# Differential scores from stacked fp32r parts instead of 32-row fp32 slices

## The chip, the cores and the metric

The kernel runs on one core of a Trainium2 chip. The metric is the device time of one execution in microseconds; three runs of the kernel before give 2672.38, 2677.52 and 2679.13, median 2677.52. TensorE is PE in the rows, VectorE is DVE, ScalarE is ACT, GpSimd is POOL; SyncE (SP) issues the weight transfers.

## What is computed

Two layers of a backbone over 512 latent tokens and 256 context tokens of width 1024. Each layer has one input projection, four branches (retention, gated linear attention, grouped-query attention, differential attention), a gated merge, an output projection and a gated convolutional MLP. The change is in the differential branch:

```python
def diff_branch(zl, zc, q_norm, k_norm, lam_vecs, subln, layer_idx, rope, need_ctx):
    ...
    q = rms_norm(qk_maps(z['dif_q']), q_norm)     # 4 heads x 2 maps, 32 numbers each
    k = rms_norm(qk_maps(z['dif_k']), k_norm)
    ...                                           # latent tokens: rotated by their place in the grid
    s = jnp.einsum('bkgqd,bksd->bkgqs', qi, k) * scale     # 128 queries at a time, 768 keys
    p = jax.nn.softmax(s, axis=-1)
    o = jnp.einsum('bkgqs,bksv->bkgqv', p, v)
    ...
    o = o[:, 0] - lam * o[:, 1]                   # the second map is subtracted from the first
```

Latent queries attend to 512 latent and 256 context keys, context queries (layer 0 only) to the 256 context keys. All is float32.

## The kernel before

Every engine has its program written out by hand, and semaphores named by keys tie them together: `at(key)` is the semaphore and count to wait for, `up(name, key)` what an instruction raises. Nothing is scheduled by a planner; the order in the file is the order on the engine. Only `gate_plan` deals out the gate projections' parts (`gate_part`, 12 fp32r matmuls of 512 or of 256 columns) among the steps of the branches, as filler for PE. The large products take both operands as a leading part and a rest in fp32r and add three products (`product`, lines 537 to 539; the token projections, lines 581 to 583).

The differential branch keeps features in `q[:, n]`: n = 0 and 1 are queries, 2 and 3 keys, tiles of 128 rows with two heads of two maps each, 32 rows a map. The keys come first (`feature_order` is 2, 3, 0, 1). DVE normalises the keys (`normalise`) and rotates each tile (`turn`, lines 2130 to 2133, after PE's `rotate`, line 733). In the order of PE stand: four feature projections, the token projection of the values (`token_projection`), the transposes of the branch before (`turn_outputs`), the rotation of the last query, then gate parts, then `softmax`.

`softmax` has one step for each query tile t and head h: 24 in layer 0, of which the last 8 are the context's with 256 columns, and 16 in layer 1. In a step PE computes the scores of the next step for both maps (`scores`, line 827: two matmuls of 512 and two of 256 columns, fp32, 32 rows each), its gate parts (`among`), the transposes of this step's weights (847) and in every second step the value products (743). The scores of map 0 lie in banks 0 and 1, those of map 1 in banks 2 and 3, and `room` makes PE wait until ACT's exponentials (1679) have read the ones before. DVE has for each step two maxima (2215) and their scaling (2216), and the difference of the two maps (2244 to 2246); in its order the difference of step n stands ahead of the maxima of step n+1. Once per query tile it normalises outputs (2224 to 2235). POOL splits weights for the products (1354, 1357) as halves come free.

## Time and profile before

| | |
|---|---|
| runs | 2672.38, 2677.52, 2679.13 us |
| profiled execution | 2680.3 us, its span 2678.5 us |
| PE busy | 2558.4 us (96%) |
| DVE, ACT, POOL busy | 1361.4 (51%), 761.3 (28%), 1483.1 (55%) |
| chain that ended last | PE 81%, DVE 9%, POOL 3%, ACT 3%, issue 2% |
| mean granted clock of PE | 0.986 |

Busy time counts instructions alone; a matmul's record overlaps the next one's, since matmuls are pipelined. The chain is followed back from the last instruction, at each step to what released it. A time in the order of time is from the start of the span. "idle before <- x" is what ended an engine's idle time.

### The profile page before, as it was taken

The page shows a single profiled execution, that of the slowest core. Times are in us where ns is not written, and L with a number is a line of the kernel's source. Part 1 is how long each engine was busy: PE and PEld are TensorE (multiplying, and loading weights), DVE is VectorE, ACT ScalarE, POOL GpSimd, SP SyncE. Part 2 cuts the span into 40 slices and gives each one's busy share as a digit, 9 for nine tenths or more (in the row PEclk, how much of TensorE's full clock was granted, in tenths as well). Part 3 has the DMA queues.
Part 4 walks back from the last instruction along what each step waited for, and adds up shares of the span by engine and source line. Part 5 has one row for each costly group of instructions (what it writes and reads, how often), then busy time and mean ns, then how long its engine had stood idle before and what let it go on. Part 6 is the DMA issues. An engine that isn't in the chain of part 4 may idle for free.

```text
span 2678.5 us, 37843 instructions
## 1 busy us (share of the span) xinstructions
PE 2558.4 (96%) x15408; PEld 2120.3 (79%) x15408; DVE 1361.4 (51%) x1877; ACT 761.3 (28%) x1276; POOL 1483.1 (55%) x1375
## 2 busy tenths in 40 slices
PE   5999999999999999999999999999998998999999
PEld 2788878877777888888878888797877777888777
DVE  3632157643577877555564462327754677521231
ACT  4611333432355511111120123133522454111200
POOL 2443457522423627666669436447834445688886
PEclk8999999999999999999999999999999999999999
DMA  7422312312213833444434462212321237333322
GB/s 270 150 74 95 111 56 70 91 45 93 78 51 98 272 110 111 125 121 117 125 102 118 125 216 77 60 48 79 79 60 48 71 122 220 114 100 95 95 85 81
DMA packets 378210, 285.10 MB, mean 106 GB/s; under 512 B 10309, under 2 KB 338729, under 8 KB 377526
## 3 DMA queue, kind: packets, MB, share of 16 engines
q1 hardware_dynamic: 375744, 279.81, 34.9%
q8 instruction: 123, 2.02, 0.3%
q10 hardware_dynamic: 1686, 2.78, 0.3%
q14 instruction: 49, 0.40, 0.0%
q0 software_dynamic: 608, 0.09, 0.0%
HBM read 253.28 MB, written 29.36 MB: 106 GB/s over the span
## 4 chain that ended last, share of the span: by engine, by line
PE 81%; DVE 9%; POOL 3%; ACT 3%; issue 2%; DMA 1%; ACTq 0%; DVEq 0%; SPq 0%; POOLq 0%
PE ps L537 18%; PE ps L538 17%; PE ps L539 17%; PE ps L1203 3%; PE ps L743 3%; PE ps L581 2%; PE ps L582 2%; PE ps L583 2%; PE ps L827 2%; DVE ffl L2485 2%; POOL w_lo L1357 2%; PE ps L847 2%; PE ps L1152 1%; POOL w_hi L1354 1%; PE ps L955 1%
## 5 line engine op out<-in xcount | busy, mean ns | idle before, releaser
L1354 POOL TENSOR_TENSOR w_hi<-ring,tiny 128x512 fp32r<-128x512 f32 x480 | 535.8, 1116 | 987.4 <-PE ps L539 581.8
L537 PE MATMUL ps<-hh,w_hi 128*128 128x512 f32 (+1 forms) x2320 | 844.4, 364 | 9.9 <-DVE hl L2039 9.0
L1357 POOL TENSOR_TENSOR w_lo<-ring,w_hi 128x512 fp32r<-128x512 f32 (+1 forms) x568 | 798.7, 1409 | 83.5 <-ACT w_hi L1560 45.8
L538 PE MATMUL ps<-hl,w_hi 128*128 128x512 f32 (+1 forms) x2320 | 820.8, 354 | 0.0
L539 PE MATMUL ps<-hh,w_lo 128*128 128x512 f32 (+1 forms) x2320 | 819.9, 353 | 0.0
L537 PEld LDWEIGHTS ps<-hh,w_hi 128*128 128x128 f32 x2320 | 443.1, 191 | 103.4 <-issue 27.1
L539 PEld LDWEIGHTS ps<-hh,w_lo 128*128 128x128 f32 x2320 | 442.9, 191 | 61.8
L538 PEld LDWEIGHTS ps<-hl,w_hi 128*128 128x128 f32 x2320 | 444.0, 191 | 56.1 <-issue 1.0
L1679 ACT ACTIVATE arena<-ps,tiny,vec 128x768 f32<-128x768 f32 (+1 forms) x120 | 108.7, 906 | 188.1 <-DVE tiny L2216 188.0
L1851 ACT ACTIVATE arena<-ps,vec 128x768 f32<-128x768 f32 (+1 forms) x44 | 39.1, 888 | 425.2 <-PE ps L539 425.2
L2494 DVE SCALAR_TENSOR_TENSOR arena<-ps,vec,arena 128x511 f32<-128x511 f32 x66 | 43.6, 661 | 221.3 <-ACT arena L1851 220.5
L537 PE MATMUL ps<-ffh,w_hi 128*128 128x512 f32 x352 | 139.7, 397 | 12.9 <-DVE ffl L2485 11.4
L1962 DVE SCALAR_TENSOR_TENSOR rope<-ring,tiny,rope 128x1024 f32<-128x1024 f32 x84 | 145.4, 1772 | 0.9
L581 PE MATMUL ps<-w_hi,hh 128*128 128x256 f32 x448 | 131.1, 293 | 7.5 <-ACT arena L1613 7.4
L539 PE MATMUL ps<-ffh,w_lo 128*128 128x512 f32 x352 | 137.1, 390 | 0.0
L538 PE MATMUL ps<-ffl,w_hi 128*128 128x512 f32 x352 | 137.1, 390 | 0.0
L582 PE MATMUL ps<-w_lo,hh 128*128 128x256 f32 x448 | 128.6, 287 | 0.0
L583 PE MATMUL ps<-w_hi,hl 128*128 128x256 f32 x448 | 128.5, 287 | 0.0
L2215 DVE TENSOR_REDUCE tiny<-ps 128x1 f32<-128x768 f32 (+1 forms) x120 | 101.3, 845 | 52.7 <-PE ps L811 34.2
L1540 ACT ACTIVATE arena<-ps 128x512 f32<-128x512 f32 (+3 forms) x108 | 59.5, 551 | 192.1 <-PE ps L539 189.7
L581 PEld LDWEIGHTS ps<-w_hi,hh 128*128 128x128 f32 x448 | 88.0, 196 | 13.8 <-ACT arena L1613 8.5
L537 PEld LDWEIGHTS ps<-ffh,w_hi 128*128 128x128 f32 x352 | 66.0, 188 | 36.9 <-DVE ffl L2485 15.8
(271 smaller groups left out, 3820.9 us busy)
## 6 DMA issues: line engine op xcount, KB each, us to landing
ring<-in_w_in SPq DMA_DIRECT2D x118, 512.0 KB, 4.0
ring<-in_w_mod SPq DMA_DIRECT2D x96, 512.0 KB, 3.9
ring<-in_w_up SPq DMA_DIRECT2D x88, 512.0 KB, 4.2
ring<-in_w_down SPq DMA_DIRECT2D x48, 512.0 KB, 3.7
ring<-in_w_out SPq DMA_DIRECT2D x32, 512.0 KB, 3.8
logits<-arena SPq DMA_DIRECT2D x32, 384.0 KB, 2.6
arena<-logits SPq DMA_DIRECT2D x32, 384.0 KB, 4.6
ring<-in_w_down SPq DMA_DIRECT2D x24, 384.0 KB, 3.2
```

The source lines that it names most:

```text
L537: pe.matmul(acc, wh[:, offset + k], hi[:, n, x:y], start=n == 0, stop=False)
L538: pe.matmul(acc, wh[:, offset + k], lo[:, n, x:y], start=False, stop=False)
L539: mm = pe.matmul(acc, wl[:, offset + k], hi[:, n, x:y], start=False, stop=n == whole - 1)
L581: pe.matmul(to, hh[:, n, ts], wh[:, :, k], start=n == 0 and bank_begins, stop=False)
L582: pe.matmul(to, hh[:, n, ts], wl[:, :, k], start=False, stop=False)
L583: mm = pe.matmul(to, hl[:, n, ts], wh[:, :, k], start=False, stop=n == KT - 1 and bank_ends)
L743: mm = pe.matmul(psum(("oT", l, b, t))[64 * s:64 * s + 64, P * c:P * c + P], vt, pt[s][:, m], start=m == key_tiles(t)[0], stop=m == NT - 1)
L1354: pool.tensor_tensor(wh[:, 0:count], w, one[:].unsqueeze(2).to_broadcast([P, count, P]), ALU.mult).then_inc(*up("w_lead", ("lead", key, j)))
L1357: pool.tensor_tensor(wl[:, 0:count], w, wh[:, 0:count].bitcast(F32), ALU.subtract).then_inc(*up("w_split", ("split", key, j)))
L1679: act.activation(prob[:, h % 2, m, lo:T], psum(key)[:, lo:T], ACT.Exp, scale=scale, bias=nmx[:, c:c + 1], accum_out=rsum[t % 2][:, 4 * m + ...
L1962: ins = dve.scalar_tensor_tensor(out=mod_sum[:, s], in0=w, scalar=cs[:, s, k:k + 1], in1=mod_sum[:, s], op0=ALU.mult, op1=ALU.add)
L2215: link(dve.tensor_reduce(nmx[:, c:c + 1], acc[:, lo:T], AX, ALU.max))
```

## The change

Ahead of the scores, queries and keys of the differential branch are laid out anew: for each of the 8 pairs of head and map one block of 128 rows for the keys (`K_STACK`), one for the latent queries (`Q_STACK`) and in layer 0 one for the context's queries (`C_STACK`), in fp32r. A block holds the map's 32 rows four times: the keys as leading part, rest, leading part, rest, the queries as leading part twice and rest twice, so that one product over 128 rows adds all four products of parts. The leading part is ACT's copy of the tile to fp32r (`leading_part`), the rest is DVE's subtraction (`resting_part`). The blocks are filled 32 rows at a time by copies (`stack_blocks`): those of leading parts by ACT (`leading_blocks`), those of rests and both of key tile 3 by DVE (`blocks`). They lie in memory that is free by then: the rope table, the feature tiles, parts of the value tiles and of `xT`. The score matmuls are fp32r over 128 rows. PE's rotation of query tile 0 moves from behind the token projection into its middle, and PE waits for the blocks of a head instead of for the last rotated tile.

```diff
@@ -256,6 +256,7 @@
 
         xT = sb("xT", [P, KT, T])
         hh_at = nc.sbuf_base
+        xT_at = hh_at - 4 * KT * T
         hh = sb("hh", [P, KT, T], F32R)
         hl = sb("hl", [P, KT, T], F32R)
         ring = sb("ring", [P, RING, KT, P])
@@ -266,6 +267,7 @@
         arena = sb("arena", [P, AREA])
         small = sb("small", [P, sum(w for _, w in SMALL)])
         rope = sb("rope", [P, 6, LAT])
+        rope_at = nc.sbuf_base - 4 * 6 * LAT
         dist = sb("dist", [P, 7 * P])
         mask = sb("mask", [P, len(LEVELS), P], U8)
         vec = sb("vec", [P, 2 * DEPTH, P])
@@ -389,6 +391,33 @@
         _, prob, pt_s = cut(6 * 256 + 2 * T, 4 * T, 2 * T)
         prob = prob.rearrange("p (b m t) -> p b m t", b=2, m=2)
         pt_s = pt_s.rearrange("p (b t) -> p b t", b=2)
+
+        k_low = nc.alloc_sbuf_tensor_at("k_low", [P, 2, T], F32R, offset=arena_at + 4 * 7 * T)
+        k_high = nc.alloc_sbuf_tensor_at("k_high", [P, 4, T], F32R, offset=arena_at + 4 * 19 * T)
+        k_x = nc.alloc_sbuf_tensor_at("k_x", [P, 2, T], F32R, offset=xT_at + 4 * 6 * T)
+        q_rope = nc.alloc_sbuf_tensor_at("q_rope", [P, 4, LAT], F32R, offset=rope_at)
+        q_low = nc.alloc_sbuf_tensor_at("q_low", [P, 4, LAT], F32R, offset=arena_at)
+        c_low = nc.alloc_sbuf_tensor_at("c_low", [P, 7, CTX], F32R, offset=arena_at + 4 * 4 * LAT)
+        c_high = nc.alloc_sbuf_tensor_at("c_high", [P, CTX], F32R, offset=arena_at + 4 * (scratch0 + 6 * 256 + 2 * T - CTX))
+        K_STACK = [k_high[:, i] for i in range(4)] + [k_low[:, i] for i in range(2)] + [k_x[:, i] for i in range(2)]
+        Q_STACK = [q_rope[:, i] for i in range(4)] + [q_low[:, i] for i in range(4)]
+        C_STACK = [c_low[:, i] for i in range(7)] + [c_high[:]]
+        ROWS_OF = {"k": ("hi", "lo", "hi", "lo"), "q": ("hi", "hi", "lo", "lo"), "c": ("hi", "hi", "lo", "lo")}
+
+        def part_of(n, which):
+
+            i = 0 if which == "hi" else 1
+            return o_flat[:, T * i:T * (i + 1)] if n == 1 else pt_s[:, i] if n == 3 else prob[:, i, 1 - i]
+
+        def stack_blocks(n, kind, which):
+
+            x, y = {"k": (0, T), "q": (0, LAT), "c": (LAT, T)}[kind]
+            stacks = {"k": K_STACK, "q": Q_STACK, "c": C_STACK}[kind]
+            for h in (2 * (n % 2), 2 * (n % 2) + 1):
+                places = [(i, m) for m in range(2) for i in range(4) if ROWS_OF[kind][i] == which]
+                for i, m in places:
+                    row = 64 * (h % 2) + 32 * m
+                    yield h, stacks[2 * h + m][32 * i:32 * i + 32], part_of(n, which)[row:row + 32, x:y], (i, m) == places[-1]
 
         G = {}
         _, bT, el, work, kd1 = cut(6 * 256, 4 * T, 4 * NT, 9 * 512, 512)
@@ -814,17 +843,21 @@
                                 mm.then_inc(*up("pe_full", ("full", key)))
 
                 def scores(t, h):
+                    if t == 0:
+                        for kind in ("k", "q"):
+                            pe.wait_ge(*at(("stack_hi", l, kind, h)))
+                            pe.wait_ge(*at(("stack_lo", l, kind, h)))
+                    if t == TL:
+                        pe.wait_ge(*at(("stack_hi", l, "c", h)))
+                        pe.wait_ge(*at(("stack_lo", l, "c", h)))
                     for m in range(maps):
-                        for s, c in room(("s", l, b, t, h, m), *((0, 1) if (m if b == "dif" else h % 2) == 0 else (2, 3))):
+                        for s, c in room(("s", l, b, t, h, m), *((0, 1) if m == 0 else (2, 3))):
                             pe.wait_ge(s, c)
                     for x, y in (segs(T) if t < TL else [(LAT, T)]):
                         for m in range(maps):
-                            key = ("s", l, b, t, h, m)
-                            if b == "dif":
-                                lo, n, qi, ki = 64 * (h % 2) + 32 * m, 32, h // 2, 2 + h // 2
-                            else:
-                                lo, n, qi, ki = 64 * (h % 2), 64, h // 2, 2 if h // 2 == h % 2 else 3
-                            mm = pe.matmul(psum(key)[:, x:y], q[lo:lo + n, qi, t * P:(t + 1) * P], q[lo:lo + n, ki, x:y],
+                            key, i = ("s", l, b, t, h, m), 2 * h + m
+                            queries = Q_STACK[i][:, t * P:(t + 1) * P] if t < TL else C_STACK[i][:, (t - TL) * P:(t - TL + 1) * P]
+                            mm = pe.matmul(psum(key)[:, x:y], queries, K_STACK[i][:, x:y],
                                            start=True, stop=True)
                             if y == T:
                                 mm.then_inc(*up("pe_full", ("full", key)))
@@ -849,8 +882,8 @@
                         mm.then_inc(*up("pe_values", ("full", key)))
 
                 order = [(t, h) for t in range(NQ[l]) for h in range(4)]
-                pe.wait_ge(*at(("turned", l, b, feature_order(b)[-1])))
                 if b == "gqa":
+                    pe.wait_ge(*at(("turned", l, b, feature_order(b)[-1])))
                     pe.wait_ge(*at(("free", ("swap", l))))
                 ahead = 1 if b == "dif" else 2
                 if b == "gqa":
@@ -1081,14 +1114,15 @@
                             if b == "gqa":
                                 projection(("t", l, b, 0), hh, hl, T, banks())
                             else:
-                                token_projection(l, b, pair, between=(lambda: gate_logits(l, 2)) if b == "gla" else None)
+                                token_projection(l, b, pair, between=(lambda: gate_logits(l, 2)) if b == "gla" else
+                                                 (lambda: rotate(l, "dif", feature_order("dif")[2])) if b == "dif" else None)
                             turned(b, slot)
                             behind(b, slot)
                         if j == 0 and BEFORE.get(b) in ("ret", "gqa"):
                             last_turn_back(l, BEFORE[b])
                         if b in ("gqa", "dif") and 1 <= j <= nf:
                             mean_squares(l, b, feature_order(b)[j - 1])
-                        if b == "dif" and lag <= j < nf + lag - 1:
+                        if b == "dif" and lag <= j < nf:
                             rotate(l, b, feature_order(b)[j - lag])
                     for pair in token_pairs(b)[lag // 2:] if b != "gla" else ():
                         token_projection(l, b, pair)
@@ -1624,6 +1658,27 @@
                     ins = halves_out(l, b, n, column)
                 ins.then_inc(*up("queries", ("turnable", l, b, n)))
 
+            def leading_part(l, n):
+
+                act.wait_ge(*at(("turned", l, "dif", n)))
+                if n == feature_order("dif")[0]:
+                    act.wait_ge(*at(("pv", l, "gqa", NQ[l] - 1, 3)))
+                if n == 0:
+                    act.wait_ge(*at(("lo", l, 2)))
+                    act.wait_ge(*at(("stack_hi", l, "k", 1)))
+                w = W[l] if is_q("dif", n) else T
+                act.activation(part_of(n, "hi")[:, 0:w].bitcast(F32R), q[:, n, 0:w], ACT.Copy).then_inc(*up("hi_ready", ("hi", l, n)))
+
+            def leading_blocks(l, n, kind):
+
+                act.wait_ge(*at(("hi", l, n)))
+                if n == 1:
+                    act.wait_ge(*at(("lo", l, n)))
+                for h, dst, src, ends in stack_blocks(n, kind, "hi"):
+                    ins = act.activation(dst, src, ACT.Copy)
+                    if ends:
+                        ins.then_inc(*up("act_stacks", ("stack_hi", l, kind, h)))
+
             def features_out(l, n):
 
                 key = ("f", l, "ret", n)
@@ -1679,6 +1734,8 @@
                         act.activation(prob[:, h % 2, m, lo:T], psum(key)[:, lo:T], ACT.Exp, scale=scale,
                                        bias=nmx[:, c:c + 1],
                                        accum_out=rsum[t % 2][:, 4 * m + h:4 * m + h + 1]).then_inc(*up("act_free", ("free", key)))
+                    if b == "dif" and n == 1 and W[l] > LAT:
+                        leading_blocks(l, 1, "c")
                     if b == "dif" and n >= 1:
                         transposed(n - 1)
                     if n == 0:
@@ -1784,8 +1841,19 @@
                             root(l, b, feature_order(b)[j - 1])
                         if b in ("gqa", "dif") and j < nf:
                             query_squares(l, b, feature_order(b)[j])
+                        if b == "dif" and j == nf - 1:
+                            leading_part(l, 2)
+                            leading_part(l, 3)
+                            leading_blocks(l, 2, "k")
+                            leading_part(l, 0)
+                            leading_blocks(l, 0, "q")
+                    if b == "dif" and W[l] > LAT:
+                        leading_blocks(l, 0, "c")
                     if b in ("gqa", "dif"):
                         turned_outputs(l, BEFORE[b])
+                    if b == "dif":
+                        leading_part(l, 1)
+                        leading_blocks(l, 1, "q")
                     if b == "ret":
                         silu_of(l, b)
                     if b == "gqa":
@@ -2141,9 +2209,38 @@
                     if n != keys[0]:
                         turn(n - 1)
                     normalise(n)
+
+                def resting_part(n):
+
+                    w = W[l] if is_q(b, n) else T
+                    dve.wait_ge(*at(("hi", l, n)))
+                    if n == 0:
+                        dve.wait_ge(*at(("stack_lo", l, "k", 1)))
+                    step(dve.tensor_tensor(part_of(n, "lo")[:, 0:w].bitcast(F32R), q[:, n, 0:w], part_of(n, "hi")[:, 0:w], ALU.subtract),
+                         "lo_ready", ("lo", l, n))
+
+                def blocks(n, kind, which):
+
+                    for h, dst, src, ends in stack_blocks(n, kind, which):
+                        ins = dve.tensor_copy(dst, src)
+                        if ends:
+                            ins.then_inc(*up("dve_stacks", (f"stack_{which}", l, kind, h)))
+
                 turn(keys[-1])
+                if b == "dif":
+                    resting_part(2)
+                    resting_part(3)
+                    blocks(2, "k", "lo")
                 for n in queries:
                     turn(n)
+                    if b == "dif":
+                        resting_part(n)
+                        blocks(n, "q", "lo")
+                        if n == 0:
+                            blocks(3, "k", "hi")
+                            blocks(3, "k", "lo")
+                            if W[l] > LAT:
+                                blocks(0, "c", "lo")
                     key, r = ("qkn", l, b, n), query_roots(l, b, n)
                     dve.wait_ge(*at(("free", key)))
                     link(dve.reciprocal(r, r))
@@ -2284,6 +2381,11 @@
                 maxima(0)
                 for n in range(len(order)):
                     t, h = order[n]
+                    if n == 1 and W[l] > LAT:
+                        for h1, dst, src, ends in stack_blocks(1, "c", "lo"):
+                            ins = dve.tensor_copy(dst, src)
+                            if ends:
+                                ins.then_inc(*up("dve_stacks", ("stack_lo", l, "c", h1)))
                     differ(n)
                     if n + 1 < len(order):
                         maxima(n + 1)
```

On DVE, layer 0, between the rotation of the last key tile and the first maximum; `q_rope`, `q_low`, `k_high`, `k_low`, `k_x`, `c_low` are the blocks. Before:

```order
403 L2130 TENSOR_TENSOR arena<-ps,rope 128x512
404 L2131 TENSOR_TENSOR arena<-arena,rope 128x512
405 L2133 TENSOR_TENSOR arena<-arena 128x512
406 L2130 TENSOR_TENSOR arena<-ps,rope 128x512
407 L2131 TENSOR_TENSOR arena<-arena,rope 128x512
408 L2133 TENSOR_TENSOR arena<-arena 128x512
409 L2149 RECIPROCAL vec<-vec 128x24
```

The first three rows turn key tile 3, the next three query tile 0. The same place now:

```order
405 L2201 TENSOR_TENSOR arena<-arena 128x512
406 L2219 TENSOR_TENSOR arena<-arena 128x768 x2
407 L2225 CAST k_high<-arena 32x768 x8
408 L2198 TENSOR_TENSOR arena<-ps,rope 128x512
409 L2199 TENSOR_TENSOR arena<-arena,rope 128x512
410 L2201 TENSOR_TENSOR arena<-arena 128x512
411 L2219 TENSOR_TENSOR arena<-arena 128x768
412 L2225 CAST q_rope<-arena 32x512 x8
413 L2225 CAST k_low<-arena 32x768 x4
414 L2225 CAST k_x<-arena 32x768 x4
415 L2225 CAST k_low<-arena 32x768 x4
416 L2225 CAST k_x<-arena 32x768 x4
```

Behind these come eight casts of 256 for the context's queries, the turn and subtraction of query tile 1, eight casts of 512, and then the first maximum: 48 casts in all, 40 in layer 1.

ACT in the same place, from its last copy of a feature tile. Before:

```order
279 L1641 ACTIVATE arena<-ps 128x768
280 L1578 ACTIVATE arena<-ps 128x768
281 L1649 ACTIVATE vec<-ps,tiny 128x24
282 L1578 ACTIVATE arena<-ps 128x768
283 L1494 ACTIVATE modv<-ps,vec 128x2 x4
284 L1540 ACTIVATE xT<-ps 128x768 x2
```

Now:

```order
280 L1670 ACTIVATE arena<-arena 128x768 x2
281 L1678 ACTIVATE k_high<-arena 32x768 x8
282 L1670 ACTIVATE arena<-arena 128x768
283 L1678 ACTIVATE q_rope<-arena 32x512 x8
284 L1612 ACTIVATE arena<-ps 128x768
285 L1704 ACTIVATE vec<-ps,tiny 128x24
286 L1612 ACTIVATE arena<-ps 128x768
287 L1528 ACTIVATE modv<-ps,vec 128x2 x4
288 L1678 ACTIVATE c_low<-arena 32x256 x8
289 L1574 ACTIVATE xT<-ps 128x768 x2
290 L1670 ACTIVATE arena<-arena 128x768
291 L1678 ACTIVATE q_low<-arena 32x512 x8
```

The copies of values (line 1578 before, 1612 now) stand between the blocks of query tile 0 and those of the context.

## Rows read from the trace of the kernel before

**Rows 1.** The page: the chain that ended last, by engine.
```profile
PE 81%; DVE 9%; POOL 3%; ACT 3%; issue 2%; DMA 1%; ACTq 0%; DVEq 0%; SPq 0%; POOLq 0%
```

**Rows 2.** Windows: length, busy PE, PEld, DVE, ACT, POOL (instructions), clock, DMA, GB/s.
```profile
697.00:706.00 9.00, 8.80 (x54) 6.97 (x53) 5.17 (x7) 3.92 (x9) 7.65 (x6) 1.00 0.22 58
714.00:806.00 92.00, 88.36 (x600) 66.87 (x598) 64.14 (x119) 46.83 (x85) 22.18 (x19) 0.96 0.18 51
2069.00:2078.00 9.00, 8.33 (x24) 5.30 (x26) 5.37 (x11) 2.70 (x5) 2.13 (x2) 0.62 0.20 55
```

**Rows 3.** Groups of PE by shape: count, busy us, mean ns, idle before.
```profile
L1203 PE MATMUL ps<-arena,ring 128*128 128x256 f32 x352 | 76.8, 380 | 0.0
```

**Rows 4.** PE in order of time: start us, duration us, what, idle before.
```profile
706.37 0.39 PE L537 MATMUL ps<-hh,w_hi 128*128 128x512 f32 x1
706.59 0.39 PE L538 MATMUL ps<-hl,w_hi 128*128 128x512 f32 x1
...
711.05 0.28 PE L539 MATMUL ps<-hh,w_lo 128*128 128x256 f32 x1
711.17 0.28 PE L537 MATMUL ps<-hh,w_hi 128*128 128x256 f32 x1
...
713.74 1.56 PE L827 MATMUL ps<-arena 32*128 32x512 f32 x8 [0.61 <-ACT arena L1679]
...
721.56 1.56 PE L827 MATMUL ps<-arena 32*128 32x512 f32 x8
723.05 0.39 PE L537 MATMUL ps<-hh,w_hi 128*128 128x256 f32 x1
...
726.73 1.56 PE L827 MATMUL ps<-arena 32*128 32x512 f32 x8 [1.33 <-ACT arena L1679]
...
806.28 0.70 PE L827 MATMUL ps<-arena 32*128 32x256 f32 x4 [0.36 <-ACT arena L1679]
...
2069.67 2.68 PE L827 MATMUL ps<-arena 32*128 32x512 f32 x8 [3.58 <-issue]
...
2077.30 1.56 PE L827 MATMUL ps<-arena 32*128 32x512 f32 x8
...
2166.25 1.56 PE L827 MATMUL ps<-arena 32*128 32x512 f32 x8
```

**Rows 5.** DVE in order of time, the fourth and fifth steps of layer 0.
```profile
723.15 0.96 DVE L2215 TENSOR_REDUCE tiny<-ps 128x1 f32<-128x768 f32 x1 [2.19 <-PE ps L827]
...
726.69 0.16 DVE L2244 RECIPROCAL tiny<-tiny 128x1 f32<-128x1 f32 x1 [1.22 <-ACT arena L1679]
...
731.83 0.16 DVE L2244 RECIPROCAL tiny<-tiny 128x1 f32<-128x1 f32 x1 [1.22 <-ACT arena L1679]
```

**Rows 6.** DVE in order of time, ahead of the first maximum of each layer.
```profile
700.66 0.69 DVE L2130 TENSOR_TENSOR arena<-ps,rope 128x512 f32<-128x512 f32 x1 [17.69 <-ACT arena L1578]
701.27 1.53 DVE L2131 TENSOR_TENSOR arena<-arena,rope 128x512 f32<-128x512 f32 x1
...
710.16 0.96 DVE L2215 TENSOR_REDUCE tiny<-ps 128x1 f32<-128x768 f32 x1 [1.69 <-PE ps L827]
...
2061.37 0.69 DVE L2130 TENSOR_TENSOR arena<-ps,rope 128x512 f32<-128x512 f32 x1 [17.45 <-ACT arena L1578]
...
2072.38 0.96 DVE L2215 TENSOR_REDUCE tiny<-ps 128x1 f32<-128x768 f32 x1 [1.56 <-PE ps L827]
```

**Rows 7.** DVE from SBUF: two lines' durations (ns min/median/max), one line in time.
```profile
L1935 DVE CAST mask<-arena x1: 627/627/627, 32.9 to 32.9; 128x896 uint8<-128x896 f32 x1
L2039 DVE TENSOR_TENSOR hl<-arena,hh x8: 957/958/1676, 56.8 to 76.8; 128x768 fp32r<-128x768 f32 x8
...
54.26 2.49 DVE L2046 TENSOR_SCALAR arena<-xT,tiny,modv 128x512 f32<-128x512 f32 x2
...
70.17 0.86 DVE L2046 TENSOR_SCALAR arena<-xT,tiny,modv 128x512 f32<-128x512 f32 x2
```

**Rows 8.** Groups of ACT by shape: a copy-like operation from SBUF.
```profile
L1836 ACT ACTIVATE arena<-arena 128x768 f32<-128x768 f32 x32 | 27.0, 847 | 17.4 <-DMA arena<-logits 15.9
```

## The prediction

> **What bounds the kernel now.** I read the views in this order: the chain of waits, then the busy time by stage, then engine by engine the order of time of the two stretches in which the differential branch works. The chain is PE for 81% of the span [rows 1], so an edit is worth what it takes off PE's own sequence, unless PE then only waits. The change touches one stage in each layer: softmax of the differential branch, with a step for each (query tile, head). In layer 0 the starts of the score matmuls of the 16 full steps run from 713.74 (the second step) to 806.28 (the first context step), 15 intervals in 92.5 us; in layer 1 the second to the sixteenth start, 2077.30 to 2166.25, are 14 intervals in 89.0 us [rows 4]. PE is busy for 96% of the first of these stretches, DVE for 70% [rows 2]. It looks like PE alone. It is not: the timeline shows two kinds of interval. One is long (6.6 to 9.5 us, as 713.74 to 721.56), in which PE works without a break and DVE waits for scores (2.19 us before 723.15) [rows 4, 5]. The other is always 5.14 to 5.2 us (721.56 to 726.73, PE idle for 1.33 at its end) [rows 4]: that is a loop over scores, two maxima on DVE, two exponentials on ACT, and back to the scores, which need the banks that the exponentials free. Every step has the same DVE round, too: from one reciprocal to the next 5.14 us (726.69 to 731.83) with little idle time in it [rows 5].
>
> **The change: scores.** A step has four score matmuls, two of 512 and two of 256 columns. Now a block takes 1.49 us (721.56 to 723.05) [rows 4]. After, the same four matmuls are fp32r with 128 rows. The product lines start an fp32r matmul of 512 columns 0.22 us after the one before it (706.37, 706.59), and one of 256 after 0.12 (711.05, 711.17) [rows 4]. So the block is 0.7 us and PE saves 0.8 us in a full step. Context steps have only the two of 256, a third of the columns, and save about 0.3.
> The Trainium skill ("TensorE: Matmul & The Clock Gate", Part 3, Packing small matmuls) says that matmuls in different row groups run at once in the array. The row that bears on it: an fp32 matmul of 256 columns costs two records, 76.8 us over 352 records, 0.44 us together [rows 3]; by that the old block would be 2 x 0.87 + 2 x 0.44 = 2.6 us if nothing overlapped, and it is 1.49. The trace agrees with the page: the two maps, 32 rows each, already run side by side. Without the page and with the price of a single fp32 matmul one would expect 1.9 us a step, 60 us in all; the measured block allows 0.8.
>
> **What a step gains.** A saving on PE is kept where PE is late, and lost where the DVE round is. I walk through the starts with three rules from the rows: scores start when both PE and the exponentials are ready; the exponentials end 4.4 us after a late score start (5.17 now, less 0.8) [rows 4], or 5.14 after the exponentials before them [rows 5], whichever is later; PE's own work is each interval without its idle, less 0.8. The 15 intervals of layer 0 come to 81.6 instead of 92.5, those of layer 1 to 76.3 instead of 89.0. The round of DVE is longer in a quarter of the steps, where the output is normalised (some 0.7 more than the exponential hides) or an operation is stretched; that takes 2 to 2.5 us off in each layer. Left are 9 and 10 us; the eight context steps give 1.5, and at the end of the stage PE catches up with DVE and waits for about 1. **Gain: 20 us** (gross it would be 32 x 0.8 + 8 x 0.3 = 28). PE is now idle more often, and in layer 0 the granted clock is already 0.96 over this stretch [rows 2]; I take 2 us for more of that. Net 18.
>
> **The change: laying out.** All of it stands ahead of the first maximum on DVE, and this is where the price is. From the order: between the last key's turn and the first maximum of layer 0, DVE gets 4 subtractions of 768, 24 casts of 32x768, 16 of 32x512 and 8 of 32x256; in layer 1 the same without the last eight, and two subtractions of 512. Nothing in the trace shows a cast from SBUF to fp32r. The nearest rows: a CAST of 896 from SBUF in 0.627 us (faster than one element a cycle would allow beside the next row), and an operation with two SBUF sources, 768 to fp32r, in 0.958 [rows 7]. I take the first: 0.50, 0.37 and 0.23 us for 768, 512 and 256, started one behind the other. The bounds are these and 0.88, 0.62, 0.33.
> Layer 0: 4 x 0.96 + 24 x 0.50 + 16 x 0.37 + 8 x 0.23 = 23.5 us, and three times some 0.9 in which DVE waits for ACT's leading part (an ACT copy of 768 from SBUF is 0.847 [rows 8]): 26.1. The cover is DVE's idle time: 17.69 before the turn of the first query, which the moved rotation makes usable, and 1.69 before the first maximum, 19.4 [rows 6]. Layer 1: 3.3 + 12 + 5.9 + 2.4 = 23.6 against 17.45 + 1.56 = 19.0 [rows 6]. So the cover is short by 6.7 and 4.6 us with every cast undisturbed.
> They are not undisturbed. The same pair of one-source DVE operations takes 0.86 us while POOL rests and 2.49 while it works [rows 7]. And POOL works just then: 7.65 of 9 us, six operations, in 697 to 706 [rows 2], when DVE will be in the 16 casts of the second key; in layer 1 and after the first gate part it is the same picture. The cost of this lies between 0 and one POOL operation (1.2 us) for each that falls in: 11 us in layer 0, 9.5 in layer 1. I take 7 and 6. From it go the stretches that DVE's turns suffer there now and will suffer elsewhere or not at all: one operation of 512 takes 1.53 where its neighbour takes 0.69 [rows 6], and there are three such in layer 0 and four in layer 1, by my reading 2 and 2.8 us.
> The Trainium skill ("SBUF — State Buffer", on the shared port pair) calls that an exclusive lock, held for a whole instruction, with the other engine fully blocked. The trace agrees (0.86 against 2.49), and by the page the upper end would be the right one: 7.5 us more than what I take.
> First maximum in layer 0: 6.7 + 7 - 2 = 12 us late. PE can't pass it: the second step's scores need banks that the first step's exponentials free; behind them in its queue are all gate products. So the start at 713.74 moves by 12. In layer 1: 4.6 + 6 - 2.8 = 8 late, of which 1.4 is free, as PE is late itself there, at half its clock: 6.6. PE stood still for 3.58 us before 2069.67, and the granted clock was then 0.62 over nine microseconds, its lower level of 1.2 GHz for most of it; from 2069.67 to 2077.30, 7.6 us, PE did what takes 4.2 at full clock [rows 2, 4]. A stall of 12 us will do this too: 3.5 us in layer 0, and 3.4 in layer 1, where the first scores and gate part now run before the stall at full clock and what is behind it runs slow. On ACT the last eight copies of 512 wait for DVE's subtraction of the last query, and the exponentials' table load stands behind them; at ACT's price for SBUF copies that makes the first exponential later by about 1 us in each layer than the maximum would. **Cost: 12 + 3.5 + 6.6 + 3.4 + 2 = 27.5 us.**
> The rest at nothing: the others of ACT's 32 and 24 small copies before the exponentials lie in its own idle time beside DVE's longer list, and its exponentials wait for the maxima anyway (uncovered they would cost 0.8 each); the 16 context copies after the second maximum fall into a long interval of PE; the rotation moved into the token product costs PE the same 1 us there; no DMA is touched.
>
> **Sum.** The profiled execution took 2680.3 us (span 2678.5); plus 27.5, less 18, is 2690. The median of the runs shown is 2.8 lower, so I forecast 2687. Likeliest, then: slower by 0.3 to 0.4%, the small difference of two large terms. What a measurement of this kernel can tell from no change is about 0.3%, 8 us.
>
> **Rivals.**
> 1. The cover all but holds: POOL's work and DVE's casts don't collide. For it: half of DVE's casts (those of the first key and query) fall where POOL is idle, and POOL waits for PE, so it may shift. Against it: 7.65 of 9 us [rows 2]. Cost 6.7 - 2 + 3.5 = 8.2 in layer 0 and 4.6 - 2.8 - 1.4 + 3.4 = 3.8 in layer 1, with ACT's 2 this is 14 against a gain of 18 to 20: 5 us faster, 2673, at the edge of what can be told. If the casts follow each other closer or ACT's 2 us don't appear, 2667.
> 2. The casts go at one element a cycle, as [rows 7]'s 0.958 for 768. Then 24 x 0.38 + 16 x 0.25 + 8 x 0.1 = 14 more in layer 0 and 13 in layer 1 over rival 1, less contention: 14 + 27 - 18 = 23 us slower, 2700, or somewhat less. For it: source and destination start on different partitions, and the output is fp32r; no row has both. Against it: the CAST of 896.
> 3. The DVE round swallows the gain: the steps save half of 20, with the forecast's cost. For it: every second interval is at 5.14 already [rows 4, 5]. Against it: the long intervals, 0.8 each. 10 us more than the forecast, 2697.
>
> **How the numbers follow.** Forecast 0.45, rival 1 0.30, rival 2 0.13, rival 3 0.12. Of the forecast's own spread (2680 to 2693 against the median 2677.5) two fifths lie within 0.3%, the rest above; of rival 1, a third falls within it. Faster 0.22; within 0.3% 0.29; slower 0.49. The range 2667 to 2701 takes in both ends of the casts' and of the contention's cost.
>
> **What would show it.** Right: the score blocks at 0.7 us; casts of 768 at 0.5 us alone and over 1 us beside POOL; the first maximum of layer 0 10 to 14 us later against the first scores, with a gap of that size on PE before the second score block and a low granted clock behind it; intervals of 5.1 in every second step, long ones shorter by 0.8. Wrong: no such gap on PE (rival 1), casts at 0.9 everywhere (rival 2), a stretch of 15 intervals that stays above 87 us (rival 3), or score blocks that are not below 1 us.

## The result and the profile after

The changed kernel takes 2693.57 us in the median of 6 runs (2689.52 to 2698.51); the kernel before, on the same chip, 2675.99 us (2672.38 to 2680.25, 6 runs). The ratio is 1.0065, with a 95% interval of 1.0051 to 1.0079: slower by 17.6 us. The forecast was 2687 us, slower, in a range of 2667 to 2701; it was 9.5 us above the 2677.5 that the kernel before had shown, so the loss measured is nearly twice the loss forecast. The direction and the mechanism were right; of the two large terms the cost was set too low. The profiled execution of the changed kernel took 2693.75 us (span 2691.9), that of before 2680.3 (span 2678.5): 13.4 us apart, and it is this difference that the rows below take apart.

The page's chain of waits. PE has lost six points of it [rows 1]; DVE and ACT have them.

```profile
PE 75%; DVE 13%; ACT 5%; POOL 3%; issue 2%; DMA 2%; ACTq 0%; DVEq 0%; SPq 0%; POOLq 0%
```

PE in order of time, score matmuls (line 860 now): start, duration, form, count, and in brackets the idle time ahead. The first line is the first block of the kernel before, the others are the changed kernel's.

```profile
708.50 1.56 PE L827 MATMUL ps<-arena 32*128 32x512 f32 x8
```

```profile
711.62 0.85 PE L860 MATMUL ps<-k_high,q_rope 128*128 128x512 f32 x4
...
733.38 1.62 PE L860 MATMUL ps<-k_high,q_rope 128*128 128x512 f32 x4 [18.03 <-ACT arena L1734]
...
741.66 0.95 PE L860 MATMUL ps<-k_low,q_low 128*128 128x512 f32 x4
...
746.11 0.94 PE L860 MATMUL ps<-k_x,q_low 128*128 128x512 f32 x4 [1.41 <-ACT arena L1734]
...
751.15 0.93 PE L860 MATMUL ps<-k_high,q_rope 128*128 128x512 f32 x4 [0.56 <-ACT arena L1734]
...
2076.64 0.85 PE L860 MATMUL ps<-k_high,q_rope 128*128 128x512 f32 x4
...
2098.27 1.62 PE L860 MATMUL ps<-k_high,q_rope 128*128 128x512 f32 x4 [18.03 <-ACT arena L1734]
```

Here is gain and loss at once. A block's record is 0.85 to 0.95 us where it was 1.56 [rows 4], and the next product starts 0.7 us after the block's start (711.62 to 712.31). But ahead of the second block PE stands for 18.03 us, in both layers, where it stood for 0.61 us in layer 0 and not at all in layer 1. Between the first and the second block there are now 21.76 us in layer 0 (5.24 before) and 21.63 in layer 1 (7.63 before).

DVE in order of time over the same stretch. The casts on line 2225 are copies into the blocks.

```profile
695.48 3.47 DVE L2225 CAST q_rope<-arena 32x512 fp32r<-32x512 f32 x8
698.99 4.72 DVE L2225 CAST k_low<-arena 32x768 fp32r<-32x768 f32 x4
703.74 4.96 DVE L2225 CAST k_x<-arena 32x768 fp32r<-32x768 f32 x4
708.73 2.25 DVE L2225 CAST k_low<-arena 32x768 fp32r<-32x768 f32 x4
711.01 2.26 DVE L2225 CAST k_x<-arena 32x768 fp32r<-32x768 f32 x4
713.30 5.98 DVE L2225 CAST c_low<-arena 32x256 fp32r<-32x256 f32 x8
...
723.07 0.96 DVE L2219 TENSOR_TENSOR arena<-arena 128x768 fp32r<-128x768 f32 x1 [0.98 <-ACT arena L1670]
724.06 3.47 DVE L2225 CAST q_low<-arena 32x512 fp32r<-32x512 f32 x8
...
728.33 0.96 DVE L2312 TENSOR_REDUCE tiny<-ps 128x1 f32<-128x768 f32 x1
```

The first maximum starts at 728.33 and stood at 710.16 [rows 6]. Scores to reduce have been there since 712.5: DVE has worked without a break, with one wait of 0.98 us, and comes late. The four groups of four casts of the second key tile are the same instructions; the first two take 1.2 us a cast in the mean, the last two 0.56. One by one, six of the first eight take 1.30 to 1.55 us and the other ten 0.55. What lies beside them is seen on POOL, in order of time:

```profile
699.05 1.39 POOL L1388 TENSOR_TENSOR w_hi<-ring,tiny 128x512 fp32r<-128x512 f32 x1 [6.81 <-PE ps L612]
700.52 1.46 POOL L1391 TENSOR_TENSOR w_lo<-ring,w_hi 128x512 fp32r<-128x512 f32 x1
...
706.23 1.49 POOL L1391 TENSOR_TENSOR w_lo<-ring,w_hi 128x512 fp32r<-128x512 f32 x1
714.06 1.04 POOL L1388 TENSOR_TENSOR w_hi<-ring,tiny 128x512 fp32r<-128x512 f32 x1 [6.34 <-PE ps L568]
715.18 1.26 POOL L1391 TENSOR_TENSOR w_lo<-ring,w_hi 128x512 fp32r<-128x512 f32 x1
```

POOL's six splits end at 707.7, and DVE's casts get fast behind them; POOL starts again at 714.06, and four of the eight small casts of 256 (5.98 us together) take 1.03 to 1.33 us with it, the other four 0.29. So exactly ten casts are slow beside ten POOL operations. Windows (length, busy PE, PEld, DVE, ACT, POOL with their instructions, clock, DMA, GB/s): the entry, the stall, and the steps behind it.

```profile
697.00:706.00 9.00, 7.84 (x52) 7.15 (x50) 8.81 (x11) 8.08 (x19) 6.79 (x5) 0.81 0.21 58
715.00:734.00 19.00, 0.97 (x5) 0.70 (x5) 14.68 (x30) 10.08 (x16) 3.67 (x4) 0.62 0.00 0
734.00:817.00 83.00, 75.13 (x548) 64.28 (x547) 64.79 (x129) 50.52 (x95) 18.95 (x16) 0.98 0.20 56
```

From these starts the 13.4 us are told off. Layer 0: the second block is 19.64 us later than before (0.7 of it from ahead of the stage), so the entry costs 18.9; the 15 intervals from there to the first context step take 82.7 us in place of 92.5, 9.9 back; context steps and tail lose 0.6 more. Layer 1: 11.6 us lost up to the second block, 5.4 won back over 14 intervals (83.6 for 89.0), and 0.5 more won back behind them. That makes 16.0 us. The other 2.6 come back where nothing was changed: the changed kernel is 10.4 us late behind layer 0's stage and 9.3 ahead of layer 1's, and 15.1 behind that and 13.4 at the end. PE's steps show why there: short stretches at half clock, matmuls of 512 columns 0.43 us apart in place of 0.22, stand in other places in the two traces. One such stretch of the kernel before lies at layer 1's entry; counted from behind it (8.0 us late at 2050 us of the kernel before) the entry costs 13.0 us and not 11.6.

### The profile page after: what moved, and what is told of

Read it like the earlier page. It is cut to its first block, busy times and chain, and to the rows that moved or that the text cites. A ratio compares the mean times of both kernels' runs of the same rounds, so it can differ in the third digit from the quotient of the medians.

```text
span 2691.9 us, 37762 instructions
## 1 busy us (share of the span) xinstructions
PE 2526.8 (94%) x15264; PEld 2114.4 (79%) x15264; DVE 1421.9 (53%) x1981; ACT 806.4 (30%) x1348; POOL 1482.1 (55%) x1375
## 4 chain that ended last, share of the span: by engine, by line
PE 75%; DVE 13%; ACT 5%; POOL 3%; issue 2%; DMA 2%; ACTq 0%; DVEq 0%; SPq 0%; POOLq 0%
PE ps L566 17%; PE ps L567 17%; PE ps L568 16%; PE ps L1237 3%; PE ps L772 3%; PE ps L610 2%; DVE ffl L2587 2%; PE ps L611 2%; PE ps L612 2%; POOL w_lo L1391 2%; ACT arena L1734 2%; PE ps L880 1%; PE ps L1186 1%; POOL w_hi L1388 1%; PE ps L988 1%
## 5 line engine op out<-in xcount | busy, mean ns | idle before, releaser
L566 PE MATMUL ps<-ffh,w_hi 128*128 128x512 f32 x352 | 139.7, 397 | 12.9 <-DVE ffl L2587 11.4
```

The lines of the kernel that those rows point to most:

```text
L566: pe.matmul(acc, wh[:, offset + k], hi[:, n, x:y], start=n == 0, stop=False)
```

## The experiments

Theory A: the whole loss is DVE's serial list ahead of the first maximum, made long by the number of its casts and by POOL's work beside them; the scores' gain is there in full. The rivals: the gain is swallowed by DVE's round; the loss is ACT's part, or the count of instructions and waits; the casts are slow by themselves. Each kernel below was timed against the kernel before on its own chip; ratios have their 95% interval. The four edits of this table ran together:

| kernel | median, us | ratio to before |
|---|---|---|
| changed kernel | 2693.57 | 1.0065 (1.0051 to 1.0079) |
| e1, scores in the old form | 2713.83 | 1.0132 (1.0118 to 1.0147) |
| e4, copies of 16 columns | 2666.21 | 0.9961 (0.9948 to 0.9973) |
| e5, POOL quiet | 2676.37 | 0.9997 (0.9985 to 1.0009) |
| e2, eight copies to ACT | 2681.78 | 1.0026 (1.0015 to 1.0037) |

**e1: the old score matmuls on the new layout.**

```
-    pe.matmul(psum(key)[:, x:y], queries, K_STACK[i][:, x:y], ...)
+    rows = slice(32 * m, 32 * m + 32)
+    pe.matmul(psum(key)[:, x:y], queries[rows].bitcast(F32), K_STACK[i][rows, x:y].bitcast(F32), ...)
```

> The changed kernel with its layout and copies kept, but each score matmul in the old form: fp32 over 32 rows (rows 32m to 32m+31 of the stacks, so the scores are not the real ones), two maps side by side. Theory A (the 128-row form is worth what the intervals showed: 9.9 us over 15 intervals in layer 0, 5.4 us over 14 in layer 1, and the loss lies wholly ahead of the second score block): a score block goes back to about 1.5 us and the time rises by 14 to 18 us to 2708 to 2712 us, with the stall before the second score block still 17 to 19 us. Rival B (DVE's round sets the intervals, so that the shorter score block is worth little): 2694 to 2699 us.

Measured: 2713.83 us, 20.3 above the changed kernel; by the ratios 18. The stall stays (16.1 us in layer 0, 17.1 in layer 1). So the new form is worth some 18 to 20 us, above A's 14 to 18, and B falls. The whole price of the layout is then this plus 17.6: 36 to 38 us.

```profile
732.24 2.93 PE L861 MATMUL ps<-k_high,q_rope 32*128 32x512 f32 x8 [16.07 <-ACT arena L1735]
...
743.69 1.56 PE L861 MATMUL ps<-k_low,q_low 32*128 32x512 f32 x8
```

The trace says more than the time. Behind its first interval e1 repeats the kernel before: 84.6 us over the next 14 intervals of layer 0 and 81.1 over the next 13 of layer 1, for 84.7 and 81.1; the changed kernel takes 74.4 and 75.0. That part, 10.3 and 6.1 us, is the new form's gain with nothing else in it. The first interval behind the stall takes 11.45 and 11.03 us in e1 where the kernel before takes 7.82, and 8.28 and 8.53 in the changed kernel. The 5.7 us between them are the form's own 0.8 us twice and 4 us of time at the clock's lower level. Together this is 22 us, as the two profiled executions differ (span 2713.8 and 2691.9).

**e4: the layout's instructions with nearly no data.** All copies narrowed; the scores read the stage's input tiles.

```
-    yield h, stacks[2 * h + m][32 * i:32 * i + 32], part_of(n, which)[row:row + 32, x:y], ...
+    yield h, stacks[2 * h + m][32 * i:32 * i + 32, 0:16], part_of(n, which)[row:row + 32, x:x + 16], ...
```

> The changed kernel with each of its block copies on DVE and ACT cut to 16 columns, and the score matmuls (same form, 128 rows of fp32r) reading another filled buffer: the layout's work is left out, its instructions and waits stay. Theory A (the loss is the copies' duration ahead of the first maximum): the stall of 18 us before the second score block nearly goes, in each layer, and the time falls to 2657 to 2665 us, below the kernel before by what the scores gain (11 to 18 us). Rival B (the waits between ACT and DVE, the two parts and the count of instructions cost as much as the copying): 2672 to 2685 us. Rival C (the step intervals lose elsewhere): 2685 us or more.

Measured: 2666.21 us, 27 below the changed kernel, and 9 below the kernel before. It lies a microsecond above A's range and far under B's. So the copies' durations are about 28 of the 36 to 38 us; the remaining 8 to 10 are the instructions, parts and waits themselves, more than I had allowed. The stall falls to 1.99 us in layer 0 but only to 6.82 in layer 1, where DVE's last turn, subtraction and eight casts again meet POOL. Its DVE trace shows one more thing. Casts of 16 columns take 0.17 us each, eight of them 1.45, but beside POOL (699 to 706) it is this:

```profile
695.10 1.45 DVE L2224 CAST q_rope<-arena 32x16 fp32r<-32x16 f32 x8
...
701.32 5.03 DVE L2224 CAST c_low<-arena 32x16 fp32r<-32x16 f32 x8
```

That is 0.63 us a cast in the mean of eight, for a sixteenth of the columns that took 0.75 in the changed kernel. One by one, four of the eight take 0.96 to 1.15 us, about as long as POOL's operation beside them (1.04 and 1.26), and four take 0.17. Beside POOL a copy's price is the place in the queue, far more than its size.

**e5: POOL all but silent.** Only in `split`, for the stage's first four gate tiles:

```
+    if key[0] == "g" and key[2] in gate_tiles(key[1])["dif"][:4]:
+        w, wh, wl = w[:, :, 0:8], wh[:, :, 0:8], wl[:, :, 0:8]
```

> The changed kernel with POOL's splitting of the weights of the stage's first four gate tiles cut to 8 of 128 columns (their logits are not the real ones), so that POOL is all but silent while DVE copies the last key tile. Theory A (DVE's copies beside POOL's splits run at half pace for want of the port that both use): the 16 copies take 9 us as in the quiet part (0.56 us each) in place of 14.3 in layer 0 and 17.7 in layer 1, the context's eight 2.3 in place of 6.0, and the first maximum comes 8 to 9 us earlier in each layer: 2676 to 2680 us. Rival B (copies into these tiles are slow by themselves, whatever POOL does): 2691 to 2695 us.

Measured: 2676.37 us, 17 below the changed kernel: A, and B falls. The casts by tile (count, ns min/median/max, first and last start, form), first in the changed kernel, then with POOL quiet:

```profile
L2225 DVE CAST k_low<-arena x16: 548/917/1549, 699.0 to 2080.8; 32x768 fp32r<-32x768 f32 x16
L2225 DVE CAST q_low<-arena x16: 417/420/424, 724.1 to 2092.6; 32x512 fp32r<-32x512 f32 x16
L2225 DVE CAST c_low<-arena x8: 284/661/1329, 713.3 to 719.0; 32x256 fp32r<-32x256 f32 x8
```

```profile
L2227 DVE CAST k_low<-arena x16: 547/551/640, 694.4 to 2058.9; 32x768 fp32r<-32x768 f32 x16
L2227 DVE CAST c_low<-arena x8: 283/286/291, 703.6 to 705.7; 32x256 fp32r<-32x256 f32 x8
```

The minima agree, the medians don't. In layer 0 the sixteen casts of the second key tile take 9.2 us here and 14.3 with POOL at work, the context's eight 2.4 and 6.0: 8.7 us from contention; in layer 1 the sixteen took 17.7 us in the changed kernel and 9.1 here, so about 8.5. In both layers it is ten casts that met ten POOL operations, at some 0.86 us more for each. The Trainium skill ("SBUF — State Buffer", on the shared port pair) speaks of an exclusive lock that blocks the other engine for a whole instruction. The two sides of this experiment agree with it in the main, as do e4's casts of 16 columns, which take as long as a POOL operation. But the lock is not DVE's loss alone: POOL's operations take 1.35 and 1.47 us in the changed kernel beside DVE's casts, and 1.04 and 1.26 beside e4's short ones. And it does not hold for every last part of an instruction: two casts and two POOL operations that take 3.4 us apart (twice 0.55, 1.04 and 1.26) take 2.86 together (701.94 to 704.80 on POOL).

**e2: the second key tile's leading copies on ACT,** in its idle 14.6 us.

```
 (ACT)  +    leading_blocks(l, 3, "k")
             leading_part(l, 1)
 (DVE)  -    blocks(3, "k", "hi")
```

> The changed kernel with the eight leading copies of the last key tile on ACT, in its idle 14.6 us and 15.8 us, in place of DVE's list. Theory A (the loss is DVE's serial list ahead of the first maximum): DVE's list is shorter by eight copies of 0.9 to 1.1 us, ACT has them done before it is wanted, the stall before the second score block falls from 18 to 10 or 11 us in each layer, and the time is 2677 to 2682 us. Rival B (what holds is ACT's part and last copies, or the clock after a stall whatever its length): 2688 us or more. A gain above 16 us would mean that DVE's other copies ran faster too.

Measured: 2681.78 us, the top of A's range, 12 below the changed kernel. PE's stall is 11.49 us and 10.96:

```profile
726.23 1.62 PE L860 MATMUL ps<-k_high,q_rope 128*128 128x512 f32 x4 [11.49 <-ACT arena L1734]
```

The second set, with the changed kernel once more (2693.33 us, ratio 1.0073, 1.0055 to 1.0090):

> The changed kernel once more, on the same chip as the versions beside it. All theories: 2690 to 2697 us, a ratio of 1.005 to 1.008 to the kernel before. Outside of this, the differences of this set would have to be read against its own value.

Both numbers lie inside what was expected.

| kernel | median, us | ratio to before |
|---|---|---|
| e3, context copies later | 2687.95 | 1.0057 (1.0040 to 1.0074) |
| f1, list shared and cut | 2676.34 | 1.0011 (1.0001 to 1.0021) |
| f2, rests subtracted directly | 2687.44 | 1.0051 (1.0033 to 1.0069) |

**e3: DVE's first eight context copies behind the first maximum.**

```
-    blocks(0, "c", "lo")        # in the list, behind blocks(3, "k", "lo")
     maxima(0)
+    for h0, dst, src, ends in stack_blocks(0, "c", "lo"): ...
```

> The changed kernel with DVE's first eight context copies (6.0 us of layer 0's list) moved from ahead of the first maximum to behind it; layer 1 has none, so nothing changes there. Theory A: the first maximum and the second score block come 5 to 6 us earlier in layer 0, at about 722.5 and 728 us, DVE does the copies in the 2.7 us in which it waits for ACT's exponential, and the time is 2688 to 2690 us. Rival B (the copies cost the same wherever they stand): 2693 to 2695 us.

Measured: 2687.95 us, the lower edge of A's range. Layer 0's second block follows the first after 17.0 us in place of 21.8, its stall is 13.26; layer 1 has its 18.04 as before. The two ratios' intervals overlap, so the time alone would not carry this; the stall does.

**f1: both, and the second query tile's part behind the first maximum too.**

```
 (ACT)  leading_blocks(l, 3, "k", (2,)); leading_part(l, 1); leading_blocks(l, 3, "k", (3,))
        # leading_blocks(l, 1, "q") behind the first exponentials
 (DVE)  maxima(0)
 +      resting_part(1); blocks(1, "q", "lo"); blocks(0, "c", "lo")
```

> The changed kernel with the list ahead of the first maximum shared out and cut: the last key tile's eight leading copies on ACT (as in the run before), and the second query tile's rests and copies (one subtraction, 8 copies on DVE, 8 on ACT) and the context's eight rests copied by DVE behind the first maximum, where only the third score block and the context wait for them. Theory A (the loss is the serial list ahead of the first maximum): the first maximum of layer 0 comes at about 712 us in place of 728.3, the second score block at about 719 us in place of 733.4 (stall 4 to 5 us), 2 to 4 us of this are given back at the third block, in layer 1 likewise, and the time is 2666 to 2673 us, below the kernel before by 2 to 9 us. Rival B (DVE and ACT are both full there, so that work put behind the first maximum delays the second and third by as much): 2677 to 2683 us, as with the key tile's copies on ACT alone.

Measured: 2676.34 us, at 1.0011. It lies between A and B, just under B's range. In layer 0 the stall is 4.89 us as expected, but 9.5 and 6.5 us to the third and fourth block (7.8 and 5.2 before) give much of it back: DVE's list is now ahead of the second maximum. In layer 1 the stall is still 8.33 us, where 4 to 5 were expected.

**f2: the second key tile's rests as two-operand subtractions straight into the blocks.**

```
-    resting_part(3); blocks(3, "k", "lo")
+    dve.tensor_tensor(dst, q[src, n, x:y], part_of(n, "hi")[src, x:y], ALU.subtract)   # eight times
```

> As the shared version, and the last key tile's rests are subtracted straight into their eight blocks (eight two-operand subtractions of 32x768, no subtraction of the whole tile ahead of them) in place of eight copies; the context's first sixteen copies stand ahead of the first maximum again. Theory A with this of POOL (a copy takes turns with POOL's splits, a two-operand operation does not): each takes 0.86 to 0.96 us beside POOL, as two-operand operations of 768 columns do elsewhere, the eight 7 to 7.5 us in place of 9.7, POOL's splits beside them 1.04 and 1.26 us in place of 1.35 and 1.47, the first maximum as early as in the shared version, and the time is 2663 to 2670 us, 2 to 4 us below the shared version. Rival B (any DVE operation beside POOL's splits is slowed): the eight take 9.7 us or more, and the time is that of the shared version or above it.

Measured: 2687.44 us, 11 above f1. A is wrong here. DVE and, beneath, POOL:

```profile
697.45 6.32 DVE L2245 TENSOR_TENSOR k_low<-arena 32x768 fp32r<-32x768 f32 x4
703.80 6.55 DVE L2245 TENSOR_TENSOR k_x<-arena 32x768 fp32r<-32x768 f32 x4
```

```profile
701.20 1.75 POOL L1389 TENSOR_TENSOR w_hi<-ring,tiny 128x512 fp32r<-128x512 f32 x1
703.03 1.86 POOL L1392 TENSOR_TENSOR w_lo<-ring,w_hi 128x512 fp32r<-128x512 f32 x1
```

An operation with two SBUF operands takes 1.6 us here in the mean of eight, more than the cast's 1.2, and holds POOL up more too. It was a wrong reading of mine that only copies take turns with POOL. The eight take 12.9 us where the eight copies took 9.7. The other edits of f2 (the context copies back ahead of the maximum, in another order on ACT) went the same way, so not all of the 11 us is the subtraction's; no run parts them.

**f3, f4, f5: cutting the list at each deadline.** The fourth head's copies are read by the fourth block, so they can stand behind the second maximum (f3), the third query's rests too (f4), and the last key rests behind the third (f5).

```
 f3     maxima(0); resting_part(1); blocks(1, "q", "lo"); blocks(0, "c", "lo"); scales(1)
        differ(0); maxima(1); blocks(3, "k", "lo", (3,)); differ(1); maxima(2) ...
 f4     blocks(0, "c", "lo"); maxima(0); resting_part(1); blocks(1, "q", "lo", (2,))
        differ(0); maxima(1); scales(1); blocks(1, "q", "lo", (3,)); blocks(3, "k", "lo", (3,)); differ(1); maxima(2) ...
 f5     as f4, but differ(1); maxima(2); blocks(3, "k", "lo", (3,)); differ(2) ...
```

> The shared version (f1), and the last key tile's copies for the fourth head (eight of its sixteen: four on DVE, four on ACT) also behind the first maximum, one step later still, since only the fourth score block reads them; the query scales of the third and fourth head and the context's last sixteen copies follow one step later too, and ACT takes the second query tile's leading part straight behind the third head's copies. Theory A (what stands in the list ahead of the first maximum counts, and behind it only what DVE's or ACT's round has no room for): layer 0's second score block comes about 4 us earlier than in f1 relative to its first, layer 1's about 6 us (f1: 8.6 and 11.9 us behind the first; here 5 and 6 us), the third and fourth give 1 to 3 us of it back, and the time is 2667 to 2672 us, a ratio of 0.997 to 1.000 to the kernel before. Rival B (both engines are full over the first three steps, so that the fourth block is as late as in f1): 2675 to 2678 us.

> As f3, with DVE's list cut once more at the places where f3's trace shows it waiting: the context's first eight rests in the 4 us in which DVE waits for the first scores, and of the second query tile's eight rests only the third head's four ahead of the second maximum; the fourth head's four, its key copies and its query scales stand behind the second maximum. Theory A (f3 lost what it gained at the second block because the list then stood ahead of the second maximum: 11.0 us of DVE's work in layer 0, 8.2 us in layer 1, each 6.2 us and more of it copies beside POOL's splits): the second maximum comes 5 to 7 us after the first in place of 14.3 and 13.4, the third score block follows the second after 8 to 10 us (f3: 14.3 and 13.2), the fourth 6 to 8 us later, and the time is 8 to 12 us below f3's: 2665 to 2669 us, a ratio of 0.996 to 0.999 to the kernel before. Rival B (work is only passed on, since the first four steps together have no room for it): 2674 to 2678 us, with the fourth block as late as in f3 (25.5 and 24.7 us after the first).

> As f4, with DVE's four rest copies of the last key tile for the fourth head moved from ahead of the third maximum to behind it, and the context's last sixteen copies moved from the third step to the fourth (ACT) and fifth (DVE). Theory A (a step counts what DVE does between two maxima; f4's trace has 5.6 us (layer 0) and 8.2 us (layer 1) of copies and scales between the second maximum and the third's first operation): the third maximum comes 2.3 us (layer 0) and 3 to 4 us (layer 1) earlier, half of it is given back at the fourth, and the time is 3 to 6 us below f4's: 2669 to 2672 us, a ratio of 0.997 to 0.9995 to the kernel before. Rival B (what is taken from the third maximum is lost at the fourth): 2673 to 2676 us, no change to f4.

| kernel | median, us | ratio to before |
|---|---|---|
| f3 | 2677.30 | 1.0014 (1.0005 to 1.0024) |
| f4 | 2674.64 | 0.9999 (0.9990 to 1.0008) |
| f5 | 2675.03 | 0.9998 (0.9988 to 1.0008) |
| f6, f5 with POOL quiet | 2671.33 | 0.9985 (0.9972 to 0.9997) |

f3's second block comes 4.4 us after its first, quicker than in the kernel before. PE in order of time, f3 and then f4:

```profile
708.18 0.85 PE L860 MATMUL ps<-k_high,q_rope 128*128 128x512 f32 x4
712.60 0.94 PE L860 MATMUL ps<-k_high,q_rope 128*128 128x512 f32 x4 [0.69 <-ACT arena L1738]
726.90 1.62 PE L860 MATMUL ps<-k_low,q_low 128*128 128x512 f32 x4 [1.83 <-ACT arena L1738]
733.73 1.62 PE L860 MATMUL ps<-k_x,q_low 128*128 128x512 f32 x4 [1.78 <-ACT arena L1738]
```

```profile
708.36 0.85 PE L860 MATMUL ps<-k_high,q_rope 128*128 128x512 f32 x4
712.73 0.94 PE L860 MATMUL ps<-k_high,q_rope 128*128 128x512 f32 x4 [0.65 <-ACT arena L1738]
722.12 0.94 PE L860 MATMUL ps<-k_low,q_low 128*128 128x512 f32 x4 [2.32 <-ACT arena L1738]
732.27 1.62 PE L860 MATMUL ps<-k_x,q_low 128*128 128x512 f32 x4 [1.83 <-DVE c_low L2421]
```

The delay walks down the steps. f3's third block is 14.3 us behind the second; in f4 that is 9.4, and the fourth comes 10.2 later, so from the first to the fourth it is 23.9 us against 25.6 in f3, and 18.2 in the kernel before (708.50 to 726.73). f5's is 22.0 us and no faster in the end. In f3 and f5 rival B was right, and f4 came to 2.7 us below f3 (4 by the ratios) where 8 to 12 were expected; its time is rival B's too. From the first maximum to the fourth block of layer 0 DVE is busy for 23.8 of 24.7 us in f3, 22.3 of 23.1 in f4 and 20.5 of 21.2 in f5: its casts and its round fill it, and where they stand moves the time by 3 or 4 us at most.

**f6: f5 with POOL quiet.**

> f5 with POOL's splits of the stage's first four gate tiles cut to 8 of 128 columns, as in the earlier run with POOL quiet (their logits are not the real ones). Theory A (what keeps f4 and f5 level with the kernel before is still DVE beside POOL's splits: eight k rests 9.7 us in place of 4.5 where they meet, the third head's four query rests 4.4 in place of 1.75, a few two-operand operations 1.3 to 2.1 in place of 0.7 to 1.0): 2.5 to 5 us come back in each layer, 2664 to 2670 us, a ratio of 0.996 to 0.998. Rival B (the number of operations in DVE's and ACT's rounds over the first four steps holds it, whatever POOL does): 2673 to 2677 us.

Measured: 2671.33 us, between the two. POOL is 3 to 4 us of what still holds f5 back, by the medians; the intervals of the two ratios overlap, so this size is loose. The first four blocks now take 18.7 us in layer 0 and 19.9 in layer 1, as in the kernel before (18.2 and 20.6), and ACT is busy for 18.7 of the 19 us from 713. The next two intervals of layer 0, where the last context copies now stand, take 14.0 us for 10.0 in the changed kernel. That the number of operations is what is left is my reading of this; no run takes operations away. No version that computes the real scores is faster than the kernel before; f4 and f5 equal it. (e4 and f6 are faster, but leave work out.)

## Why the prediction was right, and where its sum was off

The direction was right because cost and gain both were in the place said, the cost ahead of the second score block and the gain in the intervals behind it, and because the gain was near its size. The cost was not: it was half as large again as said. Rival 1 (cover holds) fell with the stall of 18 us, rival 2 (one element a cycle) with casts of 0.55 us, rival 3 (the gain swallowed) with e1. Term by term:

- **Scores.** 0.7 us a block foretold, 0.7 measured. The intervals gave 9.9 and 5.4 us, with the slow clock behind the stall in them, against 9 and 10 without it. With the clock's 1.3 and 1.5 us added it is 11.2 and 6.9: 2 more than said in layer 0 and 3 less in layer 1, and the sum is right because the two errors cancel. In layer 1 the long intervals shrank by 0.4 to 0.8 us, one not at all, where 0.8 was taken for each; why is open. The short intervals, said to stay at 5.1, take 4.4 to 4.9. e1 finds 18 to 20 us for the whole, of which some 4 are the clock's, where the prediction's gain was 20. Of the context's 1.5 us the seven intervals between its steps show 1.2 (27.3 us for 28.5); the tail behind them lost 1.8, 1.0 of it at half clock.
- **Cast pace.** 0.50, 0.37 and 0.23 us foretold; undisturbed casts take 0.551, 0.420 and 0.286 us, one every 0.57, 0.43 and 0.30. That is 0.06 or 0.07 us on each of the 48 or 40 casts: 3.2 and 2.6 us too little. What failed is not the row but the scaling of it: at the 0.52 us per thousand columns that lies between the measured casts, the row's 0.627 us for 896 columns gives 0.56, 0.43 and 0.30.
- **Contention with POOL.** 7 and 6 us foretold; 8.7 and 8.5 measured with e5, 4.2 us too little in all, where the pace was 5.8 too little. The value sat in the middle of 0 to 11 and 0 to 9.5, though both sources named, the row at 2.49 us against 0.86 [rows 7] and the page, spoke for the upper end.
- **First maximum.** 12 us late foretold for layer 0; it is 18.2 us later, 15 of it against the first scores (which are 3.1 us later themselves, at 711.62 for 708.50), where 10 to 14 was named as the sign. In layer 1, 21.4 us, 12 beyond what layer 0 hands on, where 8 was said. The two terms above account for it: 11.7 with 3.2, 1.7 and the 0.7 from ahead of the stage is 17.3; 7.8 with 2.6 and 2.5 is 12.9. The cost up to the second block, ACT's term included, was 18.9 and 11.6 us against 13 and 7.6.
- **The moved rotation.** It was put at nothing, as it costs PE the same 1 us in its new place. That step missed what it had covered: in its old place it filled PE's wait for ACT's copy of the values. PE in order of time, the kernel before and then the changed one:

```profile
698.08 1.48 PE L721 MATMUL ps<-small,arena 128*128 128x4 f32 x12
699.42 1.10 PE L733 MATMUL ps<-arena,small 128*128 128x512 f32 x2
700.73 1.50 PE L995 MATMUL ps<-small,arena 128*128 128x128 f32 x12 [0.20 <-ACT arena L1578]
```

```profile
699.62 1.48 PE L750 MATMUL ps<-small,arena 128*128 128x4 f32 x12
702.26 2.64 PE L1028 MATMUL ps<-small,arena 128*128 128x128 f32 x12 [1.16 <-ACT arena L1612]
704.69 1.61 PE L762 MATMUL ps<-arena,small 128*128 128x512 f32 x2
```

  Both times it is 2.65 us from one start to the other, but now 1.16 of it is idle. What follows is slow (2.64 us for what took 1.50, with a granted clock of 0.81 over 697 to 706), and so the first scores are 3.1 us later, 0.7 of it from ahead of the stage and 0.85 the rotation in its new place. All thirteen traces with the rotation moved have this wait of 1.16 us in layer 0, the clock's lower level right behind it, and the first scores 11.8 to 12.1 us behind the squares (line 750); the kernel before has them at 10.4, at full clock. That it is the wait that brought the clock down is my reading; no run takes it away by itself.
- **Clock behind the stall.** 3.5 and 3.4 us foretold, about 1.3 and 1.5 measured: the first interval behind the stall takes 8.28 us (733.38 to 741.66) and 8.53 where 7.0 was worked out. Within the stall the granted clock is 0.62, and 0.98 over the whole stretch that follows. Taking the 7.6 us of layer 1's first block in the kernel before as the price was too much here. But the price is not fixed: the same kernel run again (c1) takes 9.69 us for layer 0's interval, 2.7 us lost, since there the clock came back 6 us behind the block's start and not 3; and in e1, with the old form, the losses are 3.6 and 3.2. This term, too high by 4 us, covers a part of what pace and contention were short of. That is luck, and a reason why the sum came as near as it did.

Together: cost 30.5 us up to the second blocks against 20.6, and 2.8 for the clock against 6.9. The forecast was 6.6 us below the median measured; without the 2.6 us that came back where nothing was changed it would have been further off.

## What to carry over

A data layout that makes matmuls cheaper has to be paid on the engine that builds it, and what counts there is the serial list ahead of the first consumer: count its instructions, take a measured price with its start-up for each, and find what the other SBUF engines do in just those microseconds. Where DVE and POOL both work from SBUF, count POOL's operations in the stretch and charge DVE some 0.86 us for each, whatever the size of its own; a copy on ACT had its usual price. Moving work behind the first consumer helps only while the rounds behind it have idle time, so look for the next deadline before moving.
